# The two halves of each token's value side by side in u, and a seventh weight room

**Profile.** One profiled execution on the slowest core, in us unless ns is written; L12 is line 12 of the kernel. 1 busy time (PEld: TensorE's weight loads), 2 busy tenths in 40 slices (PEclk: granted clock), 3 DMA queues, 4 the chain that ended last, 5 costly groups with the idle time before them and its releaser, 6 DMA issues.

```text
span 937.8 us, 12733 instructions; the slowest of 8 cores (933.6 to 937.8 us)
## 1 busy us (share of the span) xinstructions
PE 849.4 (91%) x3772; PEld 638.9 (68%) x3772; DVE 724.2 (77%) x853; ACT 605.0 (65%) x773; POOL 84.7 (9%) x92
## 2 busy tenths in 40 slices
PE   7999999999999999999888899999989977787784
PEld 5788778888878888888766556656566545454552
DVE  2856888866766654477589999999999977788795
ACT  4743674635546543475477888888987766666783
POOL 0000233300000034002400000000000000000033
PEclk9799999999999999999798999999999999999997
DMA  8854434343433444389999999999999999999990
GB/s 271 294 179 135 142 129 171 110 170 105 166 135 134 139 144 168 135 250 329 345 308 348 325 343 342 348 331 340 343 338 331 344 346 332 341 341 343 331 332 25
DMA packets 34259, 236.31 MB, mean 252 GB/s; under 512 B 3824, under 2 KB 4080, under 8 KB 6160
## 3 DMA queue, kind: packets, MB, share of 16 engines
q1 hardware_dynamic: 34048, 234.98, 73.6%
q10 hardware_dynamic: 144, 0.52, 0.1%
HBM read 234.96 MB, written 0.52 MB: 251 GB/s over the span
## 4 chain that ended last, share of the span: by engine, by line
PE 49%; SPq 13%; DVE 12%; issue 11%; DMA 9%; ACT 5%; POOL 0%; DVEq 0%; ACTq 0%; POOLq 0%
SPq L497 12%; DVE lo L979 8%; PE ps L1572 7%; PE ps L1574 7%; PE ps L1573 7%; DMA raw<-in_w_pg 4%; DMA raw<-in_w_down 4%; ACT w_hi L595 3%; PE ps L1567 3%; PE ps L1569 3%; PE ps L1568 3%; PE ps L1779 2%; PE ps L1558 2%; PE ps L1661 2%; PE ps L1559 2%
## 5 line engine op out<-in xcount | busy, mean ns | idle before, releaser
L979 DVE TENSOR_TENSOR lo<-raw,w_hi 128x1024 fp32r<-128x1024 f32 x433 | 521.2, 1241 | 120.6 <-ACT w_hi L595 119.1
L595 ACT ACTIVATE w_hi<-raw 128x1024 fp32r<-128x1024 f32 x435 | 443.7, 1052 | 119.4 <-DMA raw<-in_w_down 39.8
L1779 PE MATMUL ps<-w_hi,a_stat 128*128 128x512 f32 x256 | 110.5, 432 | 34.3 <-DVE lo L979 34.0
L1572 PE MATMUL ps<-u,w_hi 128*128 128x512 f32 x320 | 129.1, 404 | 5.1 <-DVE lo L979 2.8
L1574 PE MATMUL ps<-u,lo 128*128 128x512 f32 x320 | 126.3, 395 | 0.0
L1573 PE MATMUL ps<-u,w_hi 128*128 128x512 f32 x320 | 126.3, 395 | 0.0
L1745 PE MATMUL ps<-w_hi,x_stat 128*128 128x512 f32 x256 | 109.7, 428 | 14.0 <-DVE lo L979 12.1
L1779 PEld LDWEIGHTS ps<-w_hi,a_stat 128*128 128x128 f32 x256 | 48.5, 190 | 83.1 <-issue 76.8
L1780 PE MATMUL ps<-lo,a_stat 128*128 128x512 f32 x256 | 101.3, 396 | 0.0
L1746 PE MATMUL ps<-lo,x_stat 128*128 128x512 f32 x256 | 101.0, 394 | 0.0
L1745 PEld LDWEIGHTS ps<-w_hi,x_stat 128*128 128x128 f32 x256 | 48.2, 188 | 59.9 <-issue 53.7
(11 more groups left out here) (221 smaller groups left out, 1033.2 us busy)
## 6 DMA issues: line engine op xcount, KB each, us to landing
raw<-in_w_up SPq DMA_DIRECT2D x64, 1024.0 KB, 16.0
raw<-in_w_down SPq DMA_DIRECT2D x64, 1024.0 KB, 32.3
raw<-in_w_in SPq DMA_DIRECT2D x54, 1024.0 KB, 5.9
raw<-in_w_out SPq DMA_DIRECT2D x16, 1024.0 KB, 11.2
raw<-in_w_pg SPq DMA_DIRECT2D x15, 1024.0 KB, 33.9
raw<-in_xT SPq DMA_DIRECT2D x3, 1024.0 KB, 16.9
raw<-in_w_pp SPq DMA_DIRECT2D x2, 1024.0 KB, 24.7
raw<-in_xT SPq DMA_DIRECT2D x4, 256.0 KB, 6.8
```

The lines of the kernel that those rows point to most:

```text
L595: act.activation(w_hi[:, hf % STAGES, :], raw_half(hf), ACT.Copy).then_inc(w_hi_ready, 1)
L979: v.tensor_tensor(lo_half(hf), raw, hi.bitcast(F32), ALU.subtract).then_inc(w_lo_ready, 1)
L1572: pe.matmul(out, hi[:, w], u[:, k, 0, :], start=first, stop=False)
L1779: pe.matmul(ps[:, bank, :], stat[:, k + i, :], hi[:, w], start=k + i == first, stop=False)
```

**Old kernel.**

| what | before |
|---|---|
| median of three runs | 943.75 us (942.64, 943.75, 961.5) |
| the profiled execution: its time, its span | 939.52 us, 937.8 us |
| spans of the 8 cores | 933.6 to 937.8 us |
| busy: TensorE matmul, VectorE, ScalarE | 849.4, 724.2, 605.0 us |
| HBM read | 234.96 MB |
| DMA share, tenths of 40 slices | 8854434343433444389999999999999999999990 |
| transfer queue between 40 and 400 us: waits for TensorE's lines L1559 and L1574 | 176.3 and 115.1 us |

**Reference program.**

```python
u = rmsnorm(h, g_mix[l])
z = u @ w_in[l]          # q f i g | q k v r | code: 7184 columns
hq, hf, hi, hg, gq, gk, gv, gr, ga = jnp.split(z, SPLIT_POINTS, axis=-1)
...
o_h = chunked_gated_recurrence(hq, k_h, hi, log_f)        # S_t = diag(f_t) S_{t-1} + (1-f_t) i_t^T, o_t = S_t^T q_t
y_h = head_rmsnorm(o_h, g_hg_norm[l]) * jax.nn.silu(hg)
...
o_g = chunked_gated_recurrence(cq * GLA_DK ** -0.5, ck, cv, log_alpha)
y_g = head_rmsnorm(o_g, g_gla_norm[l]) * jax.nn.silu(gr)
h = h + jnp.concatenate([y_h, y_g], axis=-1) @ w_out[l]
m = rmsnorm(h, g_mlp[l]) @ w_up[l]
h = h + jnp.square(jax.nn.relu(m)) @ w_down[l]
gate = jax.nn.sigmoid(rmsnorm(h, g_ple[l]) @ w_pg[l])
h = h + gate * (p[l] @ w_pp[l])
return rmsnorm(h, g_final)
```

**Patch.** High and low value of a token become neighbours in `u`. The matmuls of the projection then read `u` with a step of two elements (8 bytes), both as the streamed and as the held operand, and the engines that write `u` write with that step. The own tokens' 64 pairs are 128 neighbouring elements, so they are loaded as weights straight from `u`; the copy `u_own`, its eight instructions and its waits go. The rows of that product come out as pairs, and the matmul that adds the two parts takes another constant (`fold_pairs`). The 8 KB of `u_own`, a room for weights from the end of the first stage on, go to the ring as its seventh room, from the start.

```diff
--- before.py
+++ after.py
@@ -62,7 +62,7 @@
 C_HG, C_GLA, C_BG, C_LB, C_CONV = 64, 72, 80, 84, 92
 N_COLS = C_CONV + CONV * 16
 
-K_IDENT, K_ONES, K_FOLD, K_MASK = 0, P, 2 * P, 2 * P + OWN
+K_IDENT, K_ONES, K_FOLD, K_FOLD_PAIRS, K_MASK = 0, P, 2 * P, 2 * P + OWN, 2 * P + 2 * OWN
 N_CONST = K_MASK + (LEVELS + 1) * OWN
 
 
@@ -98,7 +98,7 @@
 HG_STEPS = (VALUE_STEPS, (2, 5, 8, 4, 7, 9, 11))
 HG_SPACE = (3, 2)
 FOLD_AT = {1: H_PAIR[2] + 5, 2: H_PAIR[3] + 5, 3: H_PAIR[4] + 5, 4: H_PAIR[5] + 6, 5: H_PAIR[6] + 3, 6: H_OUT + 3}
-RING = 6
+RING = 7
 SCRATCH = 256
 WARM = 14
 STAGES = 4
@@ -180,12 +180,10 @@
             return -(-nc.sbuf_base // 64) * 64
 
         u_region = next_address()
-        u = sb("u", [P, KT, 2, S], F32R)
+        u = sb("u", [P, KT, S, 2], F32R)
         ring_at = next_address()
         sb("ring", [P, RING, D])
         w_hi = sb("w_hi", [P, STAGES, HALF], F32R)
-        u_own_at = next_address()
-        u_own = sb("u_own", [P, KT, 2 * OWN], F32R)
         x_stat_at = next_address()
         x_stat = sb("x_stat", [P, KT, 2 * OWN], F32R)
         cols = sb("cols", [P, N_COLS])
@@ -256,6 +254,7 @@
         ident = const[:, K_IDENT:K_IDENT + P]
         ones = const[:, K_ONES:K_ONES + P]
         fold = const[:, K_FOLD:K_FOLD + OWN]
+        fold_pairs = const[:, K_FOLD_PAIRS:K_FOLD_PAIRS + OWN]
 
 
         ones_set = sem("ones_set")
@@ -268,7 +267,7 @@
         x_own_landed, stored = sem("x_own_landed"), sem("stored")
 
         w_hi_ready, w_lo_ready, half_done = sem("w_hi_ready"), sem("w_lo_ready"), sem("half_done")
-        u_hi_ready, u_lo_ready, u_own_ready = sem("u_hi_ready"), sem("u_lo_ready"), sem("u_own_ready")
+        u_hi_ready, u_lo_ready = sem("u_hi_ready"), sem("u_lo_ready")
         x_squared, x_added = sem("x_squared"), sem("x_added")
         rs_dve, rs_act = sem("rs_dve"), sem("rs_act")
         init_pool, init_dve, init_act, p_hi = sem("init_pool"), sem("init_dve"), sem("init_act"), sem("p_hi")
@@ -382,12 +381,12 @@
 
 
         ROOM_T, ROOM_Z, ROOM_KT, ROOM_V, ROOM_A, ROOM_STAT = (RING, RING + 1), RING + 2, RING + 3, RING + 4, RING + 5, RING + 9
-        ROOM_U_OWN, ROOM_CODES, ROOM_LEVELS, ROOM_PP, ROOM_ZF, ROOM_H, ROOM_X = range(ROOM_STAT + 1, ROOM_STAT + 8)
+        ROOM_CODES, ROOM_LEVELS, ROOM_PP, ROOM_ZF, ROOM_H, ROOM_X = range(ROOM_STAT + 1, ROOM_STAT + 7)
 
         u_tiles = {**{ROOM_A + g: g for g in range(UP_GROUPS)}, ROOM_ZF: 4, ROOM_H: 5, ROOM_X: 6, ROOM_PP: 7}
         room_at = [ring_at + i * D * 4 for i in range(RING)] + [t_at, t_at + D * 4, z_at, kT_at, V_at]
         room_at += [u_region + g * D * 4 for g in range(UP_GROUPS)]
-        room_at += [x_stat_at, u_own_at, codes_at, levels_at, pp_at, u_region + 32768, u_region + 40960, u_region + 49152]
+        room_at += [x_stat_at, codes_at, levels_at, pp_at, u_region + 32768, u_region + 40960, u_region + 49152]
         rooms = [nc.alloc_sbuf_tensor_at(f"raw{i}", [P, D], F32, offset=at_)[:, :] for i, at_ in enumerate(room_at)]
         lo_rooms = [nc.alloc_sbuf_tensor_at(f"lo{i}", [P, D], F32R, offset=at_) for i, at_ in enumerate(room_at)]
         n_code, n_last, n_out = (list(first for first, _ in items).index(hf) for hf in (H_CODE, H_PAIR[-1], H_OUT))
@@ -404,9 +403,9 @@
                 order.extendleft([ROOM_A + 1, ROOM_A])
             if n == n_out:
 
-                old = [slot_of[n_last + i] for i in range(6)]
-                order = deque([old[0], old[1], ROOM_A + 2, old[2], ROOM_A + 3, old[3], ROOM_ZF, ROOM_Z, old[4], ROOM_T[0],
-                               old[5], ROOM_H, ROOM_X, ROOM_T[1], ROOM_U_OWN, ROOM_A, ROOM_A + 1, ROOM_PP])
+                old = [slot_of[n_last + i] for i in range(RING)]
+                order = deque([old[0], old[1], ROOM_A + 2, old[2], ROOM_A + 3, old[3], ROOM_ZF, old[4], ROOM_Z, old[5],
+                               ROOM_T[0], ROOM_H, old[6], ROOM_X, ROOM_T[1], ROOM_A, ROOM_A + 1, ROOM_PP])
             if n == n_out + 22:
                 order.appendleft(ROOM_KT)
             if n == n_out + 25:
@@ -461,9 +460,7 @@
                         sp.wait_ge(half_done, last_half[before[n]] + 1)
                 elif n >= n_last:
 
-                    if slot == ROOM_U_OWN:
-                        sp.wait_ge(half_done, H_PAIR[-1] + 15)
-                    elif slot in u_tiles:
+                    if slot in u_tiles:
                         sp.wait_ge(half_done, H_PAIR[-1] + 2 * u_tiles[slot] + 2)
                     elif slot in (ROOM_V, ROOM_CODES, ROOM_LEVELS):
                         sp.wait_ge(b6_full, b6("out3") + 1)
@@ -602,14 +599,8 @@
                     act.wait_ge(*landed_value(x_item[k // 4]))
                 if k == 0:
                     act.wait_ge(small_landed, 16)
-                act.activation(u[:, k, 0, :], rooms[slot_of[x_item[k // 4]]][:, k % 4 * S:(k % 4 + 1) * S],
+                act.activation(u[:, k, :, 0], rooms[slot_of[x_item[k // 4]]][:, k % 4 * S:(k % 4 + 1) * S],
                                ACT.Identity, scale=col(C_MIX + k)).then_inc(u_hi_ready, 1)
-
-            def own_hi(n):
-
-                act.wait_ge(u_hi_ready, 4 * n + 4)
-                act.activation(u_own[:, 4 * n:4 * n + 4, 0:OWN], u[:, 4 * n:4 * n + 4, 0, HIST:S].bitcast(F32),
-                               ACT.Copy).then_inc(u_own_ready, 1)
 
             def x_square(n):
                 if n >= 2:
@@ -939,8 +930,6 @@
                 if hf == 1:
                     for k in (2, 3):
                         x_hi(k)
-                if hf < 16 and hf % 4 == 1:
-                    own_hi(hf // 4)
                 if hf < H_UP:
                     tasks(hf)
                 if hf >= OUT_END[0]:
@@ -981,13 +970,8 @@
             def x_lo(k):
                 v.wait_ge(u_hi_ready, k + 1)
                 x = rooms[slot_of[x_item[k // 4]]][:, k % 4 * S:(k % 4 + 1) * S]
-                v.scalar_tensor_tensor(u[:, k, 1, :], x, col(C_MIX + k), u[:, k, 0, :].bitcast(F32),
+                v.scalar_tensor_tensor(u[:, k, :, 1], x, col(C_MIX + k), u[:, k, :, 0].bitcast(F32),
                                        ALU.mult, ALU.subtract).then_inc(u_lo_ready, 1)
-
-            def own_lo(n):
-                v.wait_ge(u_lo_ready, 4 * n + 4)
-                v.tensor_copy(u_own[:, 4 * n:4 * n + 4, OWN:], u[:, 4 * n:4 * n + 4, 1, HIST:S].bitcast(F32))\
-                    .then_inc(u_own_ready, 1)
 
             def x_add(n):
                 v.wait_ge(x_squared, n + 1)
@@ -1500,8 +1484,6 @@
                 if hf == 1:
                     for k in (2, 3):
                         x_lo(k)
-                if hf < 16 and hf % 4 == 1:
-                    own_lo(hf // 4)
                 if hf < H_UP:
                     tasks(hf)
                 if hf >= OUT_END[0]:
@@ -1531,7 +1513,6 @@
                 if n == 0 and own:
 
                     if p == 1:
-                        pe.wait_ge(u_own_ready, 8)
                         pe.wait_ge(gq_dve, 2)
                     if p >= 3:
                         pe.wait_ge(own_evac, p - 2)
@@ -1549,14 +1530,14 @@
                         for c in range(4):
                             w = slice(at + c * P, at + (c + 1) * P)
                             out, shared = ps[:, 4 + c // 2, c % 2 * 256:c % 2 * 256 + 2 * GQ_N], first and c % 2 == 0
-                            pe.matmul(out, hi[:, w], u[:, k, :, S - GQ_N:], start=shared, stop=False,
+                            pe.matmul(out, hi[:, w], u[:, k, S - GQ_N:, :].rearrange("q t e -> q e t"), start=shared, stop=False,
                                       skip_group_check=True)
-                            mm = pe.matmul(out[:, 0:GQ_N], lo[:, w], u[:, k, 0, S - GQ_N:], start=False, stop=last,
+                            mm = pe.matmul(out[:, 0:GQ_N], lo[:, w], u[:, k, S - GQ_N:, 0], start=False, stop=last,
                                            skip_group_check=True)
                     elif own:
                         out, w = ps[:, 4 + p % 2, :], slice(at, at + S)
-                        pe.matmul(out, u_own[:, k, :], hi[:, w], start=first, stop=False)
-                        mm = pe.matmul(out, u_own[:, k, :], lo[:, w], start=False, stop=last)
+                        pe.matmul(out, u[:, k, HIST:, :].rearrange("q t e -> q (t e)"), hi[:, w], start=first, stop=False)
+                        mm = pe.matmul(out, u[:, k, HIST:, :].rearrange("q t e -> q (t e)"), lo[:, w], start=False, stop=last)
                     else:
                         for c in range(4):
                             if first and p:
@@ -1564,14 +1545,14 @@
                             out = ps[:, c, :]
                             if kind == "i":
                                 w, tok = slice(at, at + S), slice(c * P, (c + 1) * P)
-                                pe.matmul(out, u[:, k, 0, tok], hi[:, w], start=first, stop=False)
-                                pe.matmul(out, u[:, k, 0, tok], lo[:, w], start=False, stop=False)
```

(17 more changed lines are left out.)

**Outcome.** Change in run time: +27.6%.

The changed kernel takes 1204.18 us (median; the kernel before 943.19 us in the same comparisons): the ratio is 1.2763, 95% interval 1.2736 to 1.279, slower by 28%. That is 261 us, against a forecast of 3 us gained.

The account below looks back on a forecast made before the run. The prediction took TensorE to bound the kernel until about 400 us, then full DMA engines at 340 GB/s; with the step free, one item less left gave 943.75 - 3.1, about 940.5 us, range 934 to 950 us.

Parts of the forecast that it names:

- the first stage is set by TensorE and the rest by the DMA engines: Whole kernel: TensorE sets the pace until about 400 us; DMA engines are full from about 410 to 900 us.
- the step of 8 bytes costs the streamed read nothing: 960 matmuls streaming 512 columns of u: still one every 0.23 us, taken as free though no row had such a step.
- the other side: Streamed reads of u at half rate: another 0.23 us per matmul, about 220 us, end near 1160 us; slower by over 2%: 0.18.
- the late stages have as many rooms as before: Late stages: the seventh room is as large as the one u_own gave up, so no more rooms than before.
- the seventh room shortens the stretch of full DMA engines by one item, 3.1 us: While TensorE sets the pace the queue runs one item (1.049 MB) further ahead, taking 3.1 us off the end.
- the copies of the own tokens are off the path: First 60 us: the eight copies of u_own taken away are small and off the path.

**Why the prediction was wrong.**

The main cause: TensorE streams `u` with a step of two elements at half the rate. A matmul of 512 columns every 0.453 us instead of every 0.227 us, on an engine that was full, makes 960 x 0.226 = 217 us of the 261 us lost; with high and low values back in rows of their own and the list of rooms as in the change, the ratio fell from 1.2763 to 1.0461, that is 0.230 x 943.19 = 217 us. The rest, about 46 us, is a stop of the transfer queue: the new list of rooms for weights names one room twice.

- **That the first stage is set by TensorE and the rest by the DMA engines: right.** Both bounds hold in the changed kernel too: TensorE is full from 40 to 666 us, and the DMA engines are full (0.99 to 1.00) from 730 to 1150 us.
- **That the step of 8 bytes costs the streamed read nothing, as half of each fetched stretch is still used: wrong, and this is the step that failed.** What the runs showed in its place is 0.453 us a matmul, twice the 0.227 us of neighbours. The trace before had no streamed read with a step, so the price was assumed, and given the better odds. A step of 2 elements and, when the same interleaved `u` was read with other steps, one of 3, 4 or 8 all cost 0.43 to 0.46 us a matmul, and neighbours in it 0.23 us: at the steps tried, what counts is whether the next element is a neighbour, not how much of a stretch is used. The price that the prediction named for the other side (another 0.23 us for each of 960 matmuls, about 220 us, 1160 us) was right; with the stop of the queue removed and the step kept the kernel took 1160.0 us, beside 947.69 us of the kernel before.
- The Trainium skill, page "SBUF — State Buffer", section "Door 1: The DMA port swizzle", describes lines of 16 bytes and full bandwidth with two or more hits in a line, so that for fp32 a step of up to four elements would be free. For the streamed operand of a matmul these runs differ from that: with two elements of each 16 bytes used a matmul took 0.453 us against 0.227, with one (a step of four) 0.46 us. The measurement decides.
- **That the late stages have as many rooms as before, since the seventh ring room replaces the one that `u_own` left free: wrong.** The diff takes the rooms of the last pair's first seven items for the seven ring rooms, but the seventh of those items lies in A0, a room within `u`, which the list then holds twice; a ring room drops out, and the in-order transfer queue waits 57.6 us for an item that is far from being used. The DMA engines stand nearly still for about 40 us in a stage that they set. With the list alone mended the ratio fell from 1.2763 to 1.2277, about 46 us; mended in a kernel without the step, from 1.0461 to 1.0016, about 42 us. The new line was in the diff, and the line that sends the seventh item to A0 (`if n == n_last + 6`) stands unchanged above it in the kernel: the two could have been read together.
- **That the seventh room shortens the stretch of full DMA engines by one item, 3.1 us: wrong for this program.** With high and low values in rows of their own and the list mended, so that the room and the missing copies are all that is left, the ratio is 1.0016 (0.9989 to 1.0042). The queue is in order, and the items behind the ring's wait for places within `u` that the last pair frees: the last two items of the projection went out at 392.01 and 401.96 us, and with six ring rooms at 391.47 and 401.42 us. The room moved only what goes ahead of that gate. A list that keeps the last pair's seventh item in the ring, and so passes each gate one item ahead, was not tried. The runs were not split between the room and the eight copies; together they are worth nothing that was measured.
- **That the copies of the own tokens are off the path: nothing speaks against it;** they ended before 60 us and their removal shows in no time.

**What to carry to other kernels.**

Before the layout of a tile is changed, list every instruction that reads it, and price the one that runs most on the engine that sets the pace: here eight short copies were saved and 960 matmuls paid. Lay out for the streamed operand (neighbours), and let the held operand or the writes carry the step: in this kernel a weight load with a step of 8 bytes took 193 ns instead of 188, and the matmuls behind it followed each other every 0.233 us instead of 0.227. When a buffer is added to a rotation, follow the list of rooms through by hand, and ask which wait gates the transfers behind it; here one more buffer ahead of an in-order wait for another place brought nothing.

**What the runs showed of the hardware.**

The price of a step in the streamed operand is flat: 0.45 us at 2 and 3 elements, 0.46 at 4, 0.43 at 8, for 512 columns of fp32r, against 0.23 us for neighbours.

It hardly grew with a lower granted clock. In the changed kernel, between 240 and 320 us, core 0 had a granted clock of 0.81 in every 10 us, between the levels of 1.2 and 2.4 GHz, and core 4 one of 1.00, the level of 2.4 GHz; TensorE was busy without a break on both. The tile `u` on core 0, then on core 4, in that stretch:

```profile
L1554 PE MATMUL ps<-u,w_hi x49: 636/643/646, 240.4 to 319.9; 128*128 128x512 f32 x49
...
L1540 PE MATMUL ps<-lo,u x12: 432/434/435, 245.7 to 313.8; 128*128 128x512 f32 x12
```

```profile
L1554 PE MATMUL ps<-u,w_hi x49: 629/632/647, 241.2 to 319.4; 128*128 128x512 f32 x49
...
L1540 PE MATMUL ps<-lo,u x14: 390/394/401, 239.6 to 318.3; 128*128 128x512 f32 x14
```

A matmul that streams neighbours (L1540) takes 434 ns at 0.81 and 394 ns at 1.00; one that streams with a step (L1554) takes 643 and 632 ns, and both cores got through 49 of them. The distances agree: from one stepped matmul to the next 0.45 us on both cores, from one of neighbours to the next 0.26 us on core 0 and 0.23 us on core 4. This fits a stepped rate that the fetch of the elements sets and not TensorE's clock, but that is argued and not shown; how the fetch works inside was not tried.
